# Attention: when the second pair's transposes and value products are issued

## What was changed

In each step, TensorE transposes the second pair of the step before (`p_tr(*was, 1)`) after this step's first scores and first piece, then transposes the finished heads of two steps before (`o_tr`), runs the second piece, and multiplies the second pair of the step before by the values. Scores of the second pair and the first pair's work follow. ScalarE's order changes to match: it begins a step with the copy of the previous step's second transposes, and copies finished heads after the first two exponentials. VectorE's program is unchanged. The lines after the loop drain the last step.

```diff
--- before.py
+++ after.py
@@ -928,16 +928,17 @@
                 scores(ga, T, 0)
                 piece(0)
                 if was is not None:
+                    p_tr(*was, 1)
+                    if before_a(*was) is not None:
+                        o_tr(*before_a(*was))
+                piece(1)
+                if was is not None:
                     p_v(*was, 1)
-                piece(1)
                 scores(ga, T, 1)
+                piece(2)
                 p_tr(ga, T, 0)
-                piece(2)
+                piece(3)
                 p_v(ga, T, 0)
-                piece(3)
-                p_tr(ga, T, 1)
-                if was is not None:
-                    o_tr(*was)
                 if (ga, s) in ADA_ATTN:
                     unit("A", ADA_ATTN[ga, s])
 
@@ -1006,14 +1007,17 @@
                 pe.wait_ge(v_add.h, v_add.at(3, 15, 1))
             unit("F", gr, tg, 0)
             if n == 0:
-                p_v(3, 15, 1)
+                p_tr(3, 15, 1)
+                o_tr(3, 14)
             if n >= 2:
                 ds_o(n - 2, 3)
             unit("F", gr, tg, 1)
+            if n == 0:
+                p_v(3, 15, 1)
             unit("QB", gr, tg, 0)
+            unit("QB", gr, tg, 1)
             if n == 0:
                 o_tr(3, 15)
-            unit("QB", gr, tg, 1)
             if n == 1:
                 once(v_state, "at0")
             if n >= 1:
@@ -1392,8 +1396,12 @@
                 T = 8 + s
                 was = before_a(ga, T)
                 ends = [u[:-2] for u in attn_units(ga, s) if u[-1] == 16 and not on_dve(u[:-2])]
+                if was is not None:
+                    p_out(*was, 1)
                 p_exp(ga, T, 0)
                 p_exp(ga, T, 1)
+                if was is not None and before_a(*was) is not None:
+                    o_out(*before_a(*was))
                 proj(*ends[0])
                 p_out(ga, T, 0)
                 if was is not None:
@@ -1402,9 +1410,6 @@
                 p_exp(ga, T, 3)
                 if len(ends) == 2:
                     proj(*ends[1])
-                p_out(ga, T, 1)
-                if was is not None:
-                    o_out(*was)
 
 
         def r_f(n, hh):
@@ -1501,14 +1506,16 @@
                 r_exp(n - 1)
                 r_sbf(n - 1, 0)
             if n == 0:
+                p_out(3, 15, 1)
+                o_out(3, 14)
                 o_rstd(3, 15)
             tables_silu()
             r_f(n, 0)
             r_f(n, 1)
             r_q(n, 0)
+            r_q(n, 1)
             if n == 0:
                 o_out(3, 15)
-            r_q(n, 1)
             if n >= 2:
                 r_out(n - 2, 0)
             r_g(n, 0)
```

## The computation

```python
s = jnp.einsum('bthd,bjhd->bhtj', qc, kb).astype(jnp.float32) * scale + bias
s = jnp.where(valid, s, -jnp.inf)
p = jax.nn.softmax(s, axis=-1).astype(vb.dtype)
return jnp.einsum('bhtj,bjhd->bthd', p, vb)
...
o_a = _rmsnorm(o_a, attn_gain.reshape(ATTN_HEADS, ATTN_HEAD_DIM)).reshape(B, T, ATTN_WIDTH)
```

## Where the time went without the edit

| | |
|---|---|
| time, median of 3 runs | 2162.27 us (2138.57 to 2437.13) |
| time of the profiled execution | 2146.55 us |
| span of the profiled (slowest) core | 2145.0 us (cores: 2109.9 to 2145.0) |
| busy over the span | TensorE 85%, VectorE 39%, ScalarE 28%, GpSimd 16% |
| 500 to 600 us: TensorE, VectorE, ScalarE busy | 90.46, 69.38, 54.79 us of 100 |
| 600 to 700 us: TensorE, VectorE, ScalarE busy | 91.15, 69.56, 54.52 us of 100 |
| granted TensorE clock 400-500, 500-600, 600-700, 700-800 us | 0.88, 0.97, 0.97, 0.86 |
| DMA share in the same stretches | 0.89, 0.89, 0.77, 0.55 |

### One profiled run, no edit

One profiled execution on the slowest core, in us unless ns is written; L12 is line 12 of the kernel. 1 busy time (PEld: TensorE's weight loads), 2 busy tenths in 40 slices (PEclk: granted clock), 3 DMA queues, 4 the chain that ended last, 5 costly groups with the idle time before them and its releaser, 6 DMA issues.

```text
span 2145.0 us, 32994 instructions; the slowest of 8 cores (2109.9 to 2145.0 us)
## 1 busy us (share of the span) xinstructions
PE 1829.6 (85%) x12192; PEld 981.8 (46%) x12354; DVE 847.1 (39%) x1425; ACT 604.0 (28%) x1260; POOL 351.4 (16%) x482
## 2 busy tenths in 40 slices
PE   0118999698989699999797599999999999999997
PEld 0116666356555445555443244444444444444443
DVE  4005745176767485565547631001110111022057
ACT  3005543155556365666313430000000000000000
POOL 1220211221211102110103013221112221111000
PEclk9999999799999799999999699999999999999999
DMA  9998896888887916862869539777777775976766
GB/s 228 158 145 191 108 144 109 99 115 128 120 130 107 132 18 61 99 60 40 172 183 164 111 75 115 77 75 73 78 79 79 79 79 79 176 146 105 133 165 218
DMA packets 270525, 249.42 MB, mean 116 GB/s; under 512 B 10432, under 2 KB 252576, under 8 KB 264992
## 3 DMA queue, kind: packets, MB, share of 16 engines
q0 software_dynamic: 249216, 167.80, 64.7%
q1 hardware_dynamic: 21152, 79.50, 11.3%
HBM read 391.91 MB, written 23.12 MB: 193 GB/s over the span
## 4 chain that ended last, share of the span: by engine, by line
PE 63%; DMA 13%; DVE 8%; issue 5%; ACT 4%; another core or an unknown queue 4%; POOL 2%; DVEq 0%; ACTq 0%; SPq 0%; POOLq 0%
PE pp_S L1143 14%; PE pp_ps L1143 13%; DMA sb_slot<-w_ada 9%; PE pp_ps L707 6%; PE pp_H L1152 5%; PE pp_S L1152 5%; PE pp_ps L711 4%; PE pp_ps L1152 4%; DVE sb_sS L1793 2%; PE pp_S L707 2%; DMA zscr<-sb_x1p 2%; PE pp_ps L1074 2%; PE pp_S L711 2%; DMA sb_btab<-biastab 1%
## 5 line engine op out<-in xcount | busy, mean ns | idle before, releaser
L1143 PE MATMUL pp_S<-sb_h2T,sb_slot 128*128 128x512 bf16 x1381 | 312.5, 382 | 7.7 <-ACT sb_h2T L1196 3.7
L1143 PE MATMUL pp_ps<-sb_h2T,sb_slot 128*128 128x512 bf16 x1377 | 309.0, 379 | 1.6
L1143 PEld LDWEIGHTS pp_S<-sb_h2T,sb_slot 128*128 128x128 bf16 x1408 | 138.4, 98 | 174.4 <-issue 11.2
L1143 PEld LDWEIGHTS pp_ps<-sb_h2T,sb_slot 128*128 128x128 bf16 x1408 | 137.6, 98 | 165.7
L413 POOL DMA_DIRECT2D sb_slot<-w_f x176 | 130.6, 782 | 492.3 <-PE pp_ps L1143 465.1
L1196 ACT ACTIVATE sb_P<-sb_sS,sb_nmx 128x640 bf16<-128x640 f32 x128 | 105.0, 820 | 160.5 <-DVE sb_nmx L1798 160.4
L707 PE MATMUL pp_ps<-sb_hT,sb_half 128*128 128x512 bf16 x566 | 141.5, 396 | 2.6 <-issue 1.8
L724 PE MATMUL pp_H<-sb_c_act,sb_slot 128*128 128x1 bf16 x512 | 14.8, 165 | 150.3 <-DMA sb_slot<-w_ada 150.3
L2008 DVE TENSOR_TENSOR sb_actT<-sb_sgb,pp_S 128x512 bf16<-128x512 f32 x44 | 30.2, 688 | 265.5 <-PE pp_S L1143 255.1
L2008 DVE TENSOR_TENSOR sb_actT<-sb_sgb,pp_ps 128x512 bf16<-128x512 f32 x44 | 30.2, 687 | 261.7 <-PE pp_ps L1143 254.6
L1152 PE MATMUL pp_H<-sb_ringE,sb_actT 128*128 128x512 bf16 x520 | 128.9, 379 | 0.6
(11 more groups left out here) (206 smaller groups left out, 2522.2 us busy)
## 6 DMA issues: line engine op xcount, KB each, us to landing
sb_slot<-w_ada POOLq DMA_DIRECT2D x96, 512.0 KB, 18.4
sb_slot<-w_f POOLq DMA_DIRECT2D x176, 256.0 KB, 13.0
sb_ringE<-w_f POOLq DMA_DIRECT2D x44, 512.0 KB, 8.2
sb_xb<-xs SPq DMA_DIRECT2D x16, 1024.0 KB, 18.1
sb_slot<-w_in POOLq DMA_DIRECT2D x64, 256.0 KB, 15.5
sb_half<-w_in POOLq DMA_DIRECT2D x64, 256.0 KB, 11.5
sb_slot<-w_o POOLq DMA_DIRECT2D x20, 512.0 KB, 12.9
sb_x1p<-xs SPq DMA_DIRECT2D x8, 1024.0 KB, 13.3
```

The lines of the kernel that those rows point to most:

```text
L1143: mm = pe.matmul(ps[b_ + part], slot16[i][:, kc, part * 256 + c0:part * 256 + c0 + 128], h2T[:, kc, th_ * 512:(th_ + 1) * 512], start=kc = ...
```

## Timing with the edit

The edit cost 1.7% of the run time.

The changed kernel takes 2185.54 us (median of 4 runs, 2183.07 to 2195.8), the kernel before 2156.33 us (median of 4). Run against run the ratio is 1.0171 (95% interval 1.0123 to 1.0218): slower by some 37 us, 0.0171 of the 2150.4 us that three runs of the kernel before average (26 to 47 us by the interval).

A forecast was written before the change was run, and what follows sets the result against it. TensorE was taken as the limit in the attention stage. A net loss of about 1.0 us per step over 31 steps, about 31 us, was taken as 27 us on the profiled 2146.6 us: 2174 us, range 2146 to 2204.

The forecast's parts named there:

- The wait for the exponentials in front of the second pair's transposes: Attention stage, TensorE before the second pair's transposes: 28 waits for exponentials, 11.1 us, 0.40 us each, removed by the change.
- A new wait of about 1.4 us per step for the heads' copy: Value product of the second pair waits for the heads' copy behind two exponentials: about 1.4 us per step instead of 0.40.
- Low clock and a shorter wait for the loads of w_ada: Attention stage: half clock lengthens pieces, hiding part; slower stage shortens the 8.6 us waited for w_ada; 31 us becomes 27.
- The way to the other side: Attention steps: loads, not TensorE, pace them; new waits only replace waits for weights; about 2148 us; no separate chance given.

## Looking back

### Why the prediction was right

The forecast was 2174 us, 27 us above the profiled 2146.6, with a range of 2146 to 2204; measured were 2185.54 us. The range holds even "no change", so what counts is that the forecast named the wait that came.

Main cause, shown: the value product of the second pair waits until ScalarE has copied the finished heads of two steps back out of the PSUM bank that it writes, and the change put that copy behind the copy of the transposes and two exponentials. TensorE waits 1.7 us for it in 30 of the 32 steps, 51.4 us as the mean of the cores. With nothing but that copy moved ahead of the exponentials, the ratio to the kernel before fell from 1.0171 to 1.0048, about 26 of 37 us, and the wait left the trace. With the heads' transposes and copies alone moved later in the kernel before, the same wait came up as 3.1 us per step, and the kernel took 3.8% longer.

Point by point:

- *The wait for the exponentials in front of the second pair's transposes, 0.40 us each, goes.* Right: 12.5 us (mean of 8 cores) before, none after.
- *A new wait of about 1.4 us per step for the heads' copy.* Right in place and cause, low in size: 1.7 us, and 51.4 us in all where 31 times 1.4, or 43, were added up. Take one step of the changed kernel's slowest core. The ten transposes end at 668.92 us. From there to the end of the heads' copy the forecast had 3.51 us; 3.28 were measured (672.20). The product started only 0.25 later, at 672.45, a delay that the sum did not have, so two errors cancelled by luck. The rest of the miss is TensorE's: the heads' transposes and the second piece were added as 0.3 and up to 1.9 us, and took 1.84 together (668.92 to 670.76), so TensorE was ready earlier and waited longer.
- *Low clock and a shorter wait for the loads of w_ada take some of the loss back, 31 becomes 27 us.* This step failed. The wait for w_ada did not shrink (21.1 us before, 21.2 after), and the new wait was not hidden: the 30 waits average 1.71 us, where the step above, at a granted clock of 1.00, has 1.69. Instead TensorE's busy time in the stage grew by 7.1 us, at a granted clock of 0.92 instead of 0.93; why the clock fell is not shown.
- *Missing from the sum:* copies of value projections, put at nothing without a reason. TensorE waits 10.7 us for them, through the same order on ScalarE. With the heads' copy first and these copies ahead of the exponentials too, the kernel took 2150.17 us, ratio 0.9978, and these waits fell to 0.5 us.
- *The way to the other side: the loads pace the steps, so that the new waits only replace waiting for loads.* Not so here: the waits for w_ada stayed, and the new waits came on top. It may hold for the gain. With both orders mended the 12.5 us in front of the transposes are gone, yet the wait for w_ada stands at 32.4 us instead of 21.1 (22.6 to 43.7 on the single cores, 12.3 to 28.7 before), and the kernel is only 0.2% faster than before. That the loads cap the gain is read from these waits of one execution each; no run with earlier loads tested it.

The value product and the heads' transposes lie in different columns of one PSUM bank, so no data forces the wait. The Trainium skill, page "PSUM — Partial Sum Buffer", section "PSUM bank collisions raise a hardware error", says that two engines must not touch a bank at once even at disjoint columns of the same partitions. The kernel guards by bank accordingly; no run here shows what happens without, and none gave the heads a bank of their own.

ScalarE took its list in order: the heads' copy, its input ready at 669.04 us, started at 671.83, behind both exponentials. The Trainium skill, page "PSUM — Partial Sum Buffer", section "Engine vs sequencer instructions", says that ScalarE's queue is strictly first in, first out; the trace agrees.

### What to carry to other kernels

When work of one engine is moved later, list what waits for its buffer or bank to come free, and read the position of the freeing copy in the other engine's order: a short copy (0.37 us) behind a copy of transposes and two exponentials stopped TensorE for 1.7 us in 30 of 32 steps. Put copies that free a bank which TensorE needs ahead of work that nobody waits for yet. After removing a wait in a stage fed by loads, look whether the waits for the loads have grown: here 12.5 us of waits went and the kernel gained some 5 us (0.2%).

### What the runs showed of the hardware

Nothing of the hardware itself, but a reading of its rows: TensorE's rows, whose ends the profile models, overlap. In the changed kernel's step the piece of eight matmuls is listed with 1.90 us, but the transposes behind it start 1.74 us after it (666.46 to 668.20); those are listed with 0.72 and followed after 0.56 (668.20 to 668.76). Sums for TensorE are better taken from start to start.
